# Moving retention's tail between the projections, and the keys in three even column groups

## The chip, the cores and the metric

The kernel runs as one program on the eight cores of one Trainium2 chip, with no data exchanged between the cores. Each core has TensorE (matmuls into PSUM), VectorE (DVE), ScalarE (ACT), GpSimd (POOL) and DMA queues; SyncE (SP) issues most of the transfers. The metric is device time in microseconds of the slowest core.

## The reference

One layer of a streaming encoder. A prompt of 1024 frames is split over the cores in tiles of 128, and each core also takes one of eight running streams with 16 new frames. The model width is 1024, there are 8 heads of 64.

```
a = rms_norm(x, g_pre_mix);  proj = a @ w_in
rq, rk, rv, rg, aq, ak, av, iq, ik, iw = split(proj)
# retention: chunks, decay by distance, a recurrent state over chunks
q, k = rotary(rq), rotary(rk) * 64**-0.5
scores = (q @ k^T) * d_intra;  o = scores @ v + (q * q_dec) @ state
state = g_chunk * state + (k * k_dec)^T @ v
o_ret = silu(rg) * head_norm(o)
# attention on the 256 (prompt) or 68 (sample) best positions of an indexer
score = sum_h w_h * relu(iq_h @ ik^T / 8);  sel = top_k(score)
o_att = softmax(aq @ k_sel^T / 8 + bias) @ v_sel
h = x + rms_norm([o_ret ; o_att] @ w_out)
y = h + rms_norm(relu(rms_norm(h) @ w_up)**2 @ w_down)
```

## The kernel before

Every core holds the 1040 tokens that it needs (eight prompt tiles, the last of them its own, and 16 sample rows), transposed, as a high and a low part (`x_hi_lo`). A product of full precision in the projections is three matmuls of the parts (`three`), eight chunks deep. The weights come as blocks of 128x1024 (512 KB). In the projections a block lands in one of three raw buffers (`w_raw_early`); ScalarE copies its high part into a ring of eight (`split_hi`), and GpSimd, or VectorE for a few blocks (`by_pool`), subtracts to get the low part (`split_lo`). SyncE asks for the raw block b only when the low part of block b-3 is done (`weights_in`). TensorE waits for the low part (`wait_low`). The high part of block b goes to ScalarE when the block that had its place in the ring has been used (`last_use`). Output, up and down weights are used as they land.

The order on each engine is written by hand. TensorE does, after the norms' sums: the indexer's keys `IK` (their first 512 columns early, between x tiles 3 and 4), the values `AV`, spreads of the row scales, indexer queries `IQ`, attention keys `AK` (512, 512 and 16 columns), the indexer's scores, attention queries `AQ`, one gate block, then 18 units `kv` of retention keys and values (9 token tiles for each half of the heads; `rows_by`), each followed by the state update of the unit before it (`state`, 4 small matmuls), then two units of retention queries `rq`, three gates, the scores of attention head 0 (`qk`), retention's transposes, scores, outputs and sums of squares, the sample's attention, 16 spreads of retention's head scales, and attention by pairs of heads: scores, transposes of the probabilities (`turn`), weighing of the values (`weigh_pair`). Then come the output projection and the feed-forward part.

The choice of the 256 best runs beside the projections in 44 steps: 32 bits of a threshold, a classification, 11 steps of rank. A step is a pass of ScalarE over 128x1024 scores (`junk`), a count on VectorE for the sample, and a few VectorE operations on 128x2 that settle the next threshold. `select_plan` and `split_plan` are tables that say in which slot of the order (`("kv", 3)`, `("aq", 1)`) a step or a split stands, on ScalarE, VectorE and GpSimd alike. In a `kv` unit ScalarE keeps the values (`rv_kept`), VectorE rotates the keys (`rot_a`, `rot_b`), GpSimd adds and decays them (`r_dec`), and then TensorE's state update may go. The lines that the steps below speak of are 417 to 426 (splits), 577 (pass), 629 (values kept), 849 to 869 (settling), 996 to 998 (attention query), 1016 to 1019 (rotation), 1223 (gate and query blocks), 1266 (spread), 1374 (state).

## Time and profile before

| | |
|---|---|
| median of three runs | 488.1 us (486.49 to 508.99) |
| profiled execution | 486.45 us |
| its span, slowest core | 484.6 us (cores: 477.8 to 484.6) |
| TensorE busy | 431.7 us (89%) |
| VectorE, ScalarE, GpSimd busy | 223.9, 159.0, 124.2 us |
| HBM read | 60.72 MB |

The span runs from the first to the last instruction of one execution on the slowest core. A row of the trace gives start and duration, the engine, the line of the kernel, the operation and its operands. Ends of matmuls are modelled, so durations of neighbours overlap; the distance of the starts is the pace. "Granted clock" is the share of TensorE's 2.4 GHz that the throttle gave; 0.5 is 1.2 GHz. Idle time of an engine stands in brackets with what ended it.

### The profile page before, as it was taken

The numbers are of one execution on the slowest core, as the hardware profiler recorded it, in microseconds if no ns is written. First come the engines' busy times: TensorE is split into PE (matmuls) and PEld (weight loads), VectorE is DVE, ScalarE is ACT, GpSimd is POOL, SyncE is SP. The second block draws the span as 40 slices with busy tenths as digits, with TensorE's granted clock in tenths as the row PEclk, the third lists the DMA queues.
The fourth block names the chain that finished last, engine by engine and source line by source line (L and its number), as shares of the span: only waits on it lengthen the run. The fifth ranks groups of instructions, "written<-read, shape, count | busy, mean of one in ns | idle before, by whom it ended". The sixth has DMA issues, their size and how long they took to land.

```text
span 484.6 us, 7489 instructions; the slowest of 8 cores (477.8 to 484.6 us)
## 1 busy us (share of the span) xinstructions
PE 431.7 (89%) x2903; PEld 365.6 (75%) x2903; DVE 223.9 (46%) x564; ACT 159.0 (33%) x272; POOL 124.2 (26%) x102
## 2 busy tenths in 40 slices
PE   0299999849889999989988999998799999999993
PEld 0179898529667757767556666798799999999992
DVE  3892356496877767787785225411411111000003
ACT  2662324443465556546611125620311111000000
POOL 3594123532523223424572150000400000000002
PEclk9999879959989999999997557999799999999996
DMA  7772434231401001011126993039567888820001
GB/s 208 203 196 94 126 120 144 81 130 49 158 28 45 1 2 43 6 40 43 45 88 199 270 345 133 1 128 323 193 219 266 263 270 278 266 98 0 1 1 49
DMA packets 23306, 62.44 MB, mean 129 GB/s; under 512 B 4824, under 2 KB 9064, under 8 KB 23272
## 3 DMA queue, kind: packets, MB, share of 16 engines
q1 hardware_dynamic: 21232, 60.37, 38.9%
q10 hardware_dynamic: 2040, 1.60, 1.3%
q8 instruction: 23, 0.38, 0.3%
q14 instruction: 11, 0.09, 0.1%
HBM read 60.72 MB, written 1.24 MB: 128 GB/s over the span
## 4 chain that ended last, share of the span: by engine, by line
issue 38%; DVE 7%; PE 5%; POOL 3%; ACT 2%; DVEq 0%; POOLq 0%; ACTq 0%
DVE way L912 2%; ACT junk L577 1%; PE wide L1236 1%; DVE rank L916 1%; POOL near L762 1%; POOL r_ret L718 1%; POOL r_columns L718 1%; ACT w_hi_lo L421 1%; DVE rot_b L1019 1%; PE wide L1461 1%; PE wide L1463 1%; DVE mask_s L1042 0%; PE wide L1432 0%; PE wide L1266 0%; PE wide L1439 0%
## 5 line engine op out<-in xcount | busy, mean ns | idle before, releaser
L425 POOL TENSOR_TENSOR w_hi_lo<-w_raw_early,w_hi_lo 128x1024 fp32r<-128x1024 f32 x22 | 55.3, 2520 | 54.2 <-ACT w_hi_lo L421 54.2
L1200 PE MATMUL wide<-w_hi_lo,x_hi_lo 128*128 128x512 f32 (+1 forms) x160 | 65.3, 408 | 0.0
L1201 PE MATMUL wide<-w_hi_lo,x_hi_lo 128*128 128x512 f32 (+1 forms) x160 | 63.9, 399 | 0.0
L1202 PE MATMUL wide<-w_hi_lo,x_hi_lo 128*128 128x512 f32 (+1 forms) x160 | 63.8, 399 | 0.0
L1236 PE MATMUL wide<-h_gained,w_raw_mid 128*128 128x144 f32 x384 | 50.5, 295 | 2.9 <-ACT h_gained L685 2.9
L1236 PEld LDWEIGHTS wide<-h_gained,w_raw_mid 128*128 128x128 f32 x384 | 49.5, 197 | 3.4 <-issue 2.5
L718 POOL TENSOR_TENSOR r_columns<-mean_squares,minus_half 128x1 f32<-128x1 f32 (+1 forms) x6 | 3.2, 548 | 182.7 <-DVE mean_squares L1152 182.7
L577 ACT ACTIVATE junk<-score,key 128x1024 bf16<-128x1024 f32 x32 | 36.7, 1147 | 30.2 <-DVE key L864 28.7
L1236 PE MATMUL wide<-f,w_raw_mid 128*128 128x144 f32 x304 | 38.6, 288 | 0.0
L1236 PEld LDWEIGHTS wide<-f,w_raw_mid 128*128 128x128 f32 x304 | 37.6, 190 | 0.1
L1200 PEld LDWEIGHTS wide<-w_hi_lo,x_hi_lo 128*128 128x128 f32 (+1 forms) x160 | 28.3, 177 | 9.6
L1202 PEld LDWEIGHTS wide<-w_hi_lo,x_hi_lo 128*128 128x128 f32 (+1 forms) x160 | 28.2, 176 | 9.5
L1201 PEld LDWEIGHTS wide<-w_hi_lo,x_hi_lo 128*128 128x128 f32 (+1 forms) x160 | 28.2, 176 | 8.3
L1223 PE MATMUL wide<-x_hi_lo,w_hi_lo 128*128 128x288 f32 x96 | 28.4, 377 | 5.5 <-ACT relued L606 3.3
L1185 DVE TENSOR_SCALAR y<-wide,gains 128x144 f32<-128x144 f32 x8 | 2.9, 367 | 62.7 <-ACT sq_y L697 62.7
L1178 DVE SCALAR_TENSOR_TENSOR f_root<-wide,r_pre 128x288 f32<-128x288 f32 x16 | 7.3, 457 | 49.8 <-PE wide L1236 49.8
L741 POOL TENSOR_TENSOR rot_tmp<-rot_a,rot_b 128x256 f32<-128x256 f32 (+1 forms) x18 | 13.3, 737 | 60.3 <-DVE rot_b L1019 60.0
L421 ACT ACTIVATE w_hi_lo<-w_raw_early 128x1024 fp32r<-128x1024 f32 x27 | 27.8, 1045 | 0.0
L1223 PEld LDWEIGHTS wide<-x_hi_lo,w_hi_lo 128*128 128x128 f32 x96 | 20.2, 216 | 7.6 <-ACT relued L606 4.0
L694 ACT ACTIVATE f<-f_root 128x288 f32<-128x288 f32 x16 | 7.1, 443 | 56.6 <-DVE f_root L1178 56.6
L697 ACT ACTIVATE sq_y<-wide 128x144 f32<-128x144 f32 x8 | 2.3, 290 | 62.4 <-PE wide L1236 62.4
L1222 PE MATMUL wide<-x_hi_lo,w_hi_lo 128*128 128x144 f32 x84 | 21.5, 256 | 0.0
(273 smaller groups left out, 860.1 us busy)
## 6 DMA issues: line engine op xcount, KB each, us to landing
w_raw_mid<-in_w_blocks SPq DMA_DIRECT2D x48, 512.0 KB, 5.8
w_raw_early<-in_w_blocks SPq DMA_DIRECT2D x36, 512.0 KB, 3.6
w_raw_late<-in_w_blocks SPq DMA_DIRECT2D x15, 512.0 KB, 5.2
x_in<-in_x_p SPq DMA_DIRECT2D x7, 512.0 KB, 5.4
near<-toeplitz_scratch SPq DMA_DIRECT2D x8, 128.0 KB, 4.9
x_own<-in_x_p SPq DMA_DIRECT2D x1, 512.0 KB, 6.7
barred<-in_barred SPq DMA_DIRECT2D x1, 512.0 KB, 5.0
ramp<-in_ramp ACTq DMA_DIRECT2D x1, 512.0 KB, 3.9
```

The source lines that it names most:

```text
L421: nc.scalar.activation(w[0][:, b % RING], raw(b), ACT.Copy).then_inc(w_hi, 1)
L425: kind.tensor_tensor(w[1][:, b % RING], raw(b), w[0][:, b % RING].bitcast(F32), ALU.subtract).then_inc(w_lo[by_pool(b)], 1)
L577: nc.scalar.activation(junk[:], score[:], ACT.Sign, scale=-1.0, bias=limit, accum_out=c_sum[:, 1:2]).then_inc(sl_act, 1)
L718: power = lambda out, v: nc.gpsimd.tensor_tensor(out, v, minus_half[0:v.shape[0]].broadcast_to(list(v.shape)), ALU.pow)
L741: nc.gpsimd.tensor_tensor(dst[0:n], ra[0:n, i % 2], rb[0:n, i % 2], ALU.add).then_inc(r_rot, 1)
L912: nc.vector.tensor_tensor(way[:], c_sum[:], goal[:, 0, :], ALU.is_ge).then_inc(sl_way, 1)
L1200: nc.tensor.matmul(out, lhs[0], rhs[0], start=first, stop=False)
L1201: nc.tensor.matmul(out, lhs[0], rhs[1], start=False, stop=False)
L1202: return nc.tensor.matmul(out, lhs[1], rhs[0], start=False, stop=last)
L1222: nc.tensor.matmul(out[:, 0:n], lo, parts[:, 0, c], start=False, stop=False)
L1223: mm = nc.tensor.matmul(out[:, 0:2 * n].rearrange("p (k n) -> p k n", k=2), hi, parts[:, :, c], start=starts, stop=stops)
L1236: mm = nc.tensor.matmul(out, raw(b)[:, P * c:P * (c + 1)], src[:, c], start=first and c == 0, stop=last and c == DC - 1)
```

## The change

It does two things. The order behind the attention queries becomes: four gates, the two units of retention queries, the 18 units of keys and values, in the second half with the own tile and the sample first, and between the last of these units the four transposes (`turn_kq`), retention's scores (`ret_scores`), half of its outputs and the scores of attention head 0. What is left of retention stands between the first steps of attention, and its head scales are spread by 8 matmuls of a widened copy in place of 16. The keys of indexer and attention take 352, 352 and 336 columns in place of 512, 512 and 16, and the indexer's first group starts after x tile 2. The plans are rewritten to fit, block 20 and 22 get their low part on VectorE, and the buffers are laid out anew: the raw ring of the later weights has 22 places, and its first 17 blocks are asked for after the last `kv` unit, the tables after the ninth.

```diff
-IK, AV, IQ, AK, AQ, RG_FIRST, R_KV, RQ, RG_REST, OUT, UP, DOWN, BLOCKS = (
-    0, 1, 2, 6, 7, 11, 12, 20, 24, 27, 35, 35 + FF, 35 + 2 * FF)
-RING, RAW_EARLY, RAW_MID, RAW_LATE = 8, 3, 16, 5
+IK, AV, IQ, AK, AQ, RG, RQ, R_KV, OUT, UP, DOWN, BLOCKS = (
+    0, 1, 2, 6, 7, 11, 15, 19, 27, 35, 35 + FF, 35 + 2 * FF)
+RING, RAW_EARLY, RAW_MID, RAW_X, RAW_LATE = 8, 3, 8, 9, 5
...
 def by_pool(b):
 
-    return b in (1, 3, 5, 7, 9) if b < 10 else True
+    return b in (1, 3, 5, 7, 9) if b < 10 else b not in (20, 22)
...
-            ("ix", 6): [13], ("ix", 10): [14], ("ak", 0): [15], ("aq", 0): [16], ("aq", 1): [17], ("aq", 3): [18],
-            ("kv", 3): [19]}
-    for m in range(PAIRS):
-        plan["kv", TILES + 2 * m + 1] = [20 + m]
-        plan["rq", m // 2] = [24, 25] if m < 2 else [26]
+            ("ix", 6): [13], ("ix", 10): [14], ("aq", 1): [15], ("aq", 2): [16], ("aq", 3): [17], ("rq", 0): [18, 19, 20, 21, 22],
+            ("kv", 1): [23], ("kv", 3): [24], ("kv", 5): [25], ("kv", 7): [26]}
...
-    early = CLASSIFY * 2 // 5 + 1
-    slots = [("kv", i) for i in range(early) for _ in range(2 + i % 2 - (i == 0))]
-    slots += [("kv", i) for i in range(early, KV_UNITS) for _ in range(2 + (i == early + 2))]
-    slots += [("rq", 0)] * (SELECT_STEPS - len(slots))
+    slots = [("aq", 3), ("gate", 1), ("gate", 3)] + [("rq", i) for i in range(2) for _ in range(2)]
+    slots += [("kv", i) for i in range(KV_UNITS - 2) for _ in range(2 + (i % 3 == 0))][:SELECT_STEPS - len(slots)]
...
-                elif b == OUT + RAW_EARLY:
-
-                    sp.wait_ge(g_done, PAIRS)
+                elif b == OUT:
+
+                    sp.wait_ge(kv_done, KV_UNITS)
...
+            for m in (1, 3):
+                select(("gate", m))
+            for i in range(2):
+                split(("rq", i))
+                select(("rq", i))
...
-                if k == 3:
-                    pe.wait_ge(x_lo, 4)
-                    columns(bank[5], IK, groups[0]).then_inc(k_done, 1)
+                if k == 2:
+                    pe.wait_ge(x_lo, 3)
+                    columns(bank[5][:, 0:352], IK, key_groups[0]).then_inc(k_done, 1)
...
-            pe.wait_ge(q_raw, PAIRS + 1)
-            gate(0, RG_FIRST)
+            for m in range(PAIRS):
+                if m == 1:
+                    pe.wait_ge(s_copied, 1)
+                else:
+                    pe.wait_ge(q_raw, PAIRS + 1 + 2 * (m - 1 if m else 0))
+                gate(m, RG + m)
...
+            for i in range(KV_UNITS):
+                half, t = unit(i)
+                if i >= 2:
+                    pe.wait_ge(r_a, 2 * (i - 1) if i < 4 else i + 1)
+                rows_by(bank[i % 4][0:rows_of(t)], R_KV + 4 * half, t).then_inc(kv_done, 1)
+                if i >= 1:
+                    state(i - 1)
+                p = i - (KV_UNITS - 7)
+                if 0 <= p < PAIRS:
+                    turn_kq(p)
+                if i == KV_UNITS - 3:
+                    ret_scores()
+                if i == KV_UNITS - 2:
+
+                    pe.wait_ge(sT_kept, 4)
+                    pe.wait_ge(st_kept, 1)
+                    ret_outputs(0)
+                    ret_outputs(1).then_inc(o_done, 1)
+                    pe.wait_ge(r_a, Q_TURNS + KV_UNITS - 2)
+                    qk(0)
```

ScalarE, behind the high part of the last attention query, before the change (`w_hi_lo` is the high part of a weight block, `junk` a selection pass, `ret_values` the values kept of a `kv` unit):

```order
L421 ACTIVATE w_hi_lo<-w_raw_early 128x1024
L617 DMA s_162<-in_s 128x256
L619 DMA ramp<-in_ramp 128x1024
L577 ACTIVATE junk,c_sum<-score,key 128x1024
L629 ACTIVATE ret_values<-wide,row_scale_col 128x256
L577 ACTIVATE junk,c_sum<-score,key 128x1024 x3
L629 ACTIVATE ret_values<-wide,row_scale_col 128x256
```

And at the same place in the changed kernel:

```order
L443 ACTIVATE w_hi_lo<-w_raw_early 128x1024
L599 ACTIVATE junk,c_sum<-score,key 128x1024
L640 DMA s_162<-in_s 128x256
L642 DMA ramp<-in_ramp 128x1024
L599 ACTIVATE junk,c_sum<-score,key 128x1024 x2
L443 ACTIVATE w_hi_lo<-w_raw_early 128x1024 x5
L599 ACTIVATE junk,c_sum<-score,key 128x1024 x7
L656 ACTIVATE ret_values<-wide,row_scale_col 128x256
```

The split of block 17 is followed by three passes, then by the five splits of blocks 18 to 22, then by seven passes before the first values are kept.

TensorE, in the changed kernel, behind the dense matmuls of the last but two, last but one and last `kv` unit (`k_decayed` rows are the state updates; the dense rows between them are left out):

```order
L1454 MATMUL wide<-ret_values,k_decayed 64x64 x4
L1498 MATMUL wide<-kq 128x128 x8
L1505 MATMUL wide<-kq 16x16 x8
...
L1513 MATMUL wide<-sT,ret_values_own 64x128 x2
L1515 MATMUL wide<-kq,state 64x128 x2
L1517 MATMUL wide<-sT_s,ret_values_own 64x16 x2
L1519 MATMUL wide<-kq,s_162 64x16 x2
...
L1560 MATMUL wide<-att_keys_s,aq_s 64x272 x2
L1561 MATMUL wide<-mask_s,fold 128x272
```

Before, these same operations stood in one piece behind all projections:

```order
L1439 MATMUL wide<-kq 128x128 x8
L1445 MATMUL wide<-kq 16x16 x8
L1452 MATMUL wide<-att_keys_s,aq_s 64x272 x2
L1453 MATMUL wide<-mask_s,fold 128x272
L1461 MATMUL wide<-sT,ret_values_own 64x128 x2
L1463 MATMUL wide<-kq,state 64x128 x2
L1465 MATMUL wide<-sT_s,ret_values_own 64x16 x2
L1467 MATMUL wide<-kq,s_162 64x16 x2
```

Retention's scores and its first outputs have moved ahead of the last dense units; the sample's attention stays behind them.

## Rows read from the trace of the kernel before

**Rows 1.** Busy time by stage: stretch, length, PE, PEld, DVE, ACT, POOL, clock, DMA share, GB/s.

```profile
65.40:75.70 10.30, 10.30 (x66) 10.30 (x66) 6.28 (x12) 4.42 (x6) 2.47 (x1) 0.75 0.34 108
...
120.80:248.84 128.04, 123.56 (x625) 88.67 (x623) 97.70 (x334) 71.21 (x119) 47.92 (x47) 0.99 0.15 48
248.84:261.00 12.16, 10.03 (x65) 8.37 (x65) 9.32 (x25) 1.42 (x3) 8.42 (x9) 1.00 0.30 93
261.00:295.50 34.50, 33.91 (x200) 22.54 (x200) 10.54 (x28) 5.46 (x14) 8.21 (x6) 0.51 0.95 298
295.50:318.44 22.94, 20.40 (x236) 17.12 (x235) 10.25 (x38) 14.95 (x20) 0.00 (x0) 0.99 0.01 4
...
343.46:484.60 141.14, 132.78 (x1064) 131.83 (x1064) 16.81 (x35) 12.03 (x31) 4.51 (x7) 0.96 0.47 154
```

**Rows 2.** Waits of TensorE: line, what it waited for, us in total, times, longest.

```profile
PE wide L1374 <- issue: 2.5, 1, 2.5
...
PE wide L1374 <- POOL k_decayed L743: 1.9, 1, 1.9
```

**Rows 3.** Timeline of TensorE, end of the indexer's keys: start, us, the rest.

```profile
59.50 0.40 PE L1202 MATMUL wide<-x_hi_lo,w_hi_lo 128*128 128x512 f32 x1
59.73 0.17 PE L1200 MATMUL wide<-x_hi_lo,w_hi_lo 128*128 128x16 f32 x1
...
62.33 3.08 PE L1266 MATMUL wide<-ident,row_scale_col 128*128 128x128 f32 x18
```

**Rows 4.** Timelines of VectorE, TensorE and GpSimd at the start, one after the other.

```profile
20.35 1.21 DVE L807 TENSOR_TENSOR x_hi_lo<-x_gain,x_hi_lo 128x1024 fp32r<-128x1024 f32 x1
...
24.76 0.79 PE L1200 MATMUL wide<-x_hi_lo,w_hi_lo 128*128 128x512 f32 x1 [0.76 <-DVE x_hi_lo L807]
...
26.21 0.63 PE L1200 MATMUL wide<-x_hi_lo,w_hi_lo 128*128 128x512 f32 x1
26.64 0.63 PE L1201 MATMUL wide<-x_hi_lo,w_hi_lo 128*128 128x512 f32 x1
...
29.88 3.39 POOL L425 TENSOR_TENSOR w_hi_lo<-w_raw_early,w_hi_lo 128x1024 fp32r<-128x1024 f32 x1
```

**Rows 5.** Timelines between the attention queries and the first state.

```profile
118.66 0.40 PE L1223 MATMUL wide<-x_hi_lo,w_hi_lo 128*128 128x288 f32 x1 [0.27 <-DVE att_queries L996]
...
120.49 4.84 POOL L425 TENSOR_TENSOR w_hi_lo<-w_raw_early,w_hi_lo 128x1024 fp32r<-128x1024 f32 x2 [2.88 <-ACT w_hi_lo L421]
...
120.95 2.11 DVE L956 TENSOR_TENSOR queries_lo<-att_queries,queries_hi 128x128 fp32r<-128x128 f32 x1 [0.38 <-ACT queries_hi L611]
122.98 2.38 DVE L957 COPY aq_s<-att_queries 128x16 f32<-128x16 f32 x1
...
127.21 0.31 DVE L998 SCALAR_TENSOR_TENSOR att_queries<-att_queries,row_scale 128x144 f32<-128x144 f32 x1
127.89 0.29 DVE L956 TENSOR_TENSOR queries_lo<-att_queries,queries_hi 128x128 fp32r<-128x128 f32 x1 [0.38 <-ACT queries_hi L611]
...
134.52 1.15 ACT L577 ACTIVATE junk<-score,key 128x1024 bf16<-128x1024 f32 x1 [1.44 <-DVE key L864]
...
136.38 1.15 ACT L577 ACTIVATE junk<-score,key 128x1024 bf16<-128x1024 f32 x1 [0.62 <-DVE key L864]
```

**Rows 6.** The page's costliest groups: the high parts, busy us, mean ns.

```profile
L421 ACT ACTIVATE w_hi_lo<-w_raw_early 128x1024 fp32r<-128x1024 f32 x27 | 27.8, 1045 | 0.0
```

**Rows 7.** Timeline of ScalarE: values kept of key/value units 9 to 13.

```profile
185.50 0.47 ACT L629 ACTIVATE ret_values<-wide,row_scale_col 128x256 f32<-128x256 f32 x1
...
192.36 0.45 ACT L629 ACTIVATE ret_values<-wide,row_scale_col 128x256 f32<-128x256 f32 x1
...
199.02 0.46 ACT L629 ACTIVATE ret_values<-wide,row_scale_col 128x256 f32<-128x256 f32 x1
...
205.93 0.45 ACT L629 ACTIVATE ret_values<-wide,row_scale_col 128x256 f32<-128x256 f32 x1
...
214.29 0.45 ACT L629 ACTIVATE ret_values<-wide,row_scale_col 128x256 f32<-128x256 f32 x1
```

**Rows 8.** TensorE's groups by form from 284 to 291.3 us: the spreads.

```profile
L1266 PE MATMUL wide<-ident,r_ret 128*64 128x128 f32 x16 | 5.5, 448 | 0.0
L1266 PE MATMUL wide<-ident,r_ret 16*64 16x16 f32 x16 | 3.1, 274 | 0.0
```

568 lines of the change are left out of this document (317 added, 251 removed).

## The prediction

> **What bounds the kernel now.** I read the busy time by stage first [rows 1]. TensorE works nearly without a pause from the first key projection to the end: 123.56 of 128.04 us in the stretch of the gate, key/value and query projections of retention (120.80 to 248.84), 33.91 of 34.50 in the retention tail (261.00 to 295.50), 132.78 of 141.14 in the feed-forward part. No transfer ends a wait of TensorE after the start; the waits of TensorE in the projections are two, 2.5 us at the first state update and 1.9 us at the one of the threshold's classification [rows 2]. So time is won only by less TensorE time, by a faster TensorE clock, or by fewer waits. The last columns of rows 1 show the largest reserve: in the 34.50 us of the tail the granted clock is 0.51, which is 1.2 of 2.4 GHz, with the engine busy. At full clock the 33.91 us would be 17.3.
>
> **Part A, even column groups.** A weight block against 512 token columns moves on every 0.23 us, and the 16 columns of the sample take 24 matmuls from 59.73 to 62.33, 2.60 us [rows 3]. A set of keys is thus 24 x (0.233 + 0.233 + 0.108) = 13.8 us. For 352 columns the trace has no row; between 0.108 (16 columns) and 0.233 (512) I take the column time plus what the 512 have over theirs (352/2.4 GHz + 0.02 = 0.167; 336: 0.160), so 24 x (0.167 + 0.167 + 0.160) = 11.9, 1.9 less. The bound from above is a straight line between 16 and 512 (0.193), which makes 13.7 and gains nothing. The attention keys have the gain whole: -1.9.
>
> For the indexer's keys it is smaller. Their first group starts with three x tiles, when the low half of tile 2 is done (20.35 + 1.21 = 21.6), not at 24.76, but the values behind it wait for the low half of weight block 1, which GpSimd ends at 29.88 + 3.39 = 33.3 in either kernel [rows 4]. So the head start is idle time. What moves behind 33.3 is 24 x 160 columns, and the two later groups are 24 x 0.327 = 7.85 where 24 x 0.341 = 8.2 was: -0.3. Two effects of the clock stand against each other. In before the indexer's query projections behind the narrow group, 65.40 to 75.70, have a mean granted clock of 0.75 [rows 1], which is half of them at 1.2 GHz, about 2.5 us lost; without the narrow group I take this away. But TensorE now stands nearly idle for 5 us before 33.3, and it starts at half clock after an idle time: its first matmuls at 24.76 were spaced 0.43 us where 0.23 is full speed, for 4.5 us [rows 4]. Repeated at 33.3 this costs 2.1. A: -1.9 - 0.3 - 2.5 + 2.1 = **-2.6** (-6 to 0).
>
> **Part B, what stands before the first retention projection.** In before one gate follows the four attention queries and the keys/values start at once, since their blocks 12 to 15 have long been split. Now four gates come first (118.66 + 4 x 2.1 = 127.0, the pace of a gate block), and then the queries of retention, which need blocks 15 to 18. Block 18 is split where the order of ScalarE has it: behind the split of 17 and behind three selection passes. I follow this chain from the fourth attention query on VectorE. In before it is scaled at 127.21, because two low halves on GpSimd from 120.49 (4.84 us) held VectorE up: a 128x128 subtract took 2.11 us and a copy of 16 columns 2.38, while the same subtract one query later took 0.29 [rows 5]. The new plan puts blocks 15, 16, 17 at queries 1, 2, 3, again in the midst of these. From the scaled query on: high half and split of 17 on ScalarE 0.35 + 1.05; pass 0 1.35 and its settling on VectorE 0.75; pass 1 beside two gates (1.6), a count (0.5) and a settling (0.7); pass 2 1.35; high half of 18 1.05; low half on GpSimd 2.45. Sum 11.2 us (a pass with its settling is 1.86 where nothing else stands between, 134.52 to 136.38 [rows 5]; the split's high half is 1045 ns [rows 6]). With the scaled query at 127.2 and 1.2 us of low half 17 against the first settling, block 18 is ready at 139.6; with nothing held up at all the two operations are 4.0 shorter, the scaled query comes at 123.2 and the block is there at 134.4. TensorE, ready at 127.0, waits 7.4 to 12.6 us. I take 11, nearer to the upper end, since the trace shows the hold-up where GpSimd and VectorE meet. After such an idle time I take a start at 1.2 GHz like that of rows 4 again, a little shorter, +1.8. B: **+12.8** (9.2 to 14.4).
>
> The Trainium skill, SBUF — State Buffer, section "Who interferes with whom", says that a VectorE operation with two SBUF inputs and a GpSimd operation that reads SBUF exclude each other, and the second waits for the whole first. The 2.11 us against 0.29 agree. By that rule alone the wait is 12.6 us and B 14.4; without any exclusion 7.4 and 9.2.
>
> **Part C, the waits inside the projections.** In before these are 2.5 and 1.9 us [rows 2], and the clock of 0.99 over 128.04 us [rows 1] is 1.3 us more: 5.7. In after ScalarE cannot pass block 22 before about 7 us after block 18 (raw blocks come through three landing buffers, each freed by the low half three before), then seven selection passes stand before the first values are kept. That puts the first key rotation about 2 us behind the state that needs it: +2.3. From there the selection must keep pace. The distance from one kept value tile to the next in before is 6.86 for two passes and a split (185.50 to 192.36), 6.66 for three passes (192.36 to 199.02), 8.36 with the classification (205.93 to 214.29) [rows 7]; two passes are one 1.86 less, 4.8. TensorE's unit is 128.04 less the 5.7, over 20, 6.1. Now units 1, 3, 5, 7 have a split, every third has three passes, unit 10 the classification; with a reserve of some 2.3 us the excess, unit by unit, is 2.4, and 0.5 for the sample's state and the kq copies in between. C: 2.3 + 2.9 - 5.7 = **-0.5** (-3 to +8, if every unit were as late as the classified one).
>
> **Part D, the tail.** From 248.84 to 318.44 are 69.6 us in before, with 10.03 + 33.91 + 20.40 = 64.3 busy and, at full clock, 10.0 + 17.3 + 20.4 = 47.7 us of work [rows 1]. Of the 16 spreads of the head scales eight vanish for two wide copies on VectorE: all are 5.5 + 3.1 us of busy rows at half clock, partly one over the other [rows 8], so eight are about 1.8 at full. Left: 45.9. About 14 of this (three gates, the transposes, scores, half of the outputs, head 0) now stands among the projections, which surround it with dense work, so I price it at full clock. The rest, 32 us, comes behind the last projection, with waits of 3.3: for logits 2 and 3 behind the two ungated outputs, for the wide copies, for the first kept probabilities. Its start is again small and half-height matmuls. In before the clock fell at about 261 with TensorE busy and came back at 295.5, behind the first pair of head scores [rows 1]. I take 12 us at half clock, +6. New length 45.9 + 3.3 + 6 = 55.2. D: **-14.4** (-20.4 if the clock holds, -2 if it stays low to the end of attention's first half as in before).
>
> Hidden or free: the output weights now wait for the last projection, 17 blocks of 0.52 MB at the 298 GB/s of 261.00 to 295.50 [rows 1], 30 us, under a tail of 41; if it were 30, they would begin to cost. The mask and bias tables are asked for after the ninth unit, ahead of nine more. The ring of 22 for 24 weight blocks is covered, since the feed-forward part takes 154 GB/s on the mean [rows 1].
>
> **Sum.** -2.6 + 12.8 - 0.5 - 14.4 = -4.7. The profiled execution took 486.45 (span 484.6); the median of the three shown is 488.1 and the lowest 486.49. Forecast 486.45 - 4.7, about **481.8 us**: a large gain at the tail, most of which is given back by a wait that the new order makes.
>
> **Rivals.** (1) *The wait is short and the tail stays warm.* B at 9.2 or less (9 if the selection passes slip by) and D at -20.4: -2.6 + 9.2 - 0.5 - 20.4 = -14.3, 472 us. For it: from 295.50 to 318.44 TensorE was idle for 2.5 us in all and the clock stayed at 0.99 [rows 1]. Against: it fell at 261 without any gap. Chance 0.28. The Trainium skill, TensorE: Matmul & The Clock Gate, section "HAM oscillation — how this bites in real kernels", tells of the clock falling in idle gaps between bursts; by that alone the tail, which has none beyond 2 us, stays at full clock and the result is 6 us lower than forecast. The fall at 261 speaks against it. (2) *Slower: the selection falls behind.* It starts its fourth pass some 12 us later than now while 41 of 44 are left. If each of the 16 units is bound by ScalarE and VectorE at 6.9 us (a unit with a split) rather than 6.1, C is +11, and with D at -8, because a late mask delays the logits, the sum is -2.6 + 12.8 + 11 - 8 = +13, 499 us. It decides from 6.6 us a unit on. For it: every distance of rows 7 is above 6.1. Against: they are from the busiest units, and one with two passes and no split is 4.8. Chance 0.14. (3) *Nothing to be seen*: D near -10 because the clock stays low behind the last projection, 486 us; it is part of my own case's upper half.
>
> **Chances.** My case 0.58, 474 to 490; rival 1 0.28; rival 2 0.14. The border of faster by over 2% (about what a measurement of this kernel can tell from no change) is 476.7, which rival 1 passes and the low end of mine. Range for 8 in 10: 471 to 494. Faster 0.34, same 0.55, slower 0.11.
>
> **What would show it.** In the waits of TensorE of the changed kernel: one of 8 to 13 us before the first query projection of retention, released by GpSimd's low half, is B right; none above 3 us is B wrong. By stage: clock 1.0 through the projections; 0.5 for about 12 us behind the last one is D right. Between kept value tiles no distance beyond 9 us. The clock at 64 to 70 and at 33 to 38 settles A. The forecast is wrong if the order of ScalarE lets block 18 pass earlier than I read, or if the lag of the selection grows through the units.

## The result and the profile after

The changed kernel takes 494.84 us (median of four, 493.25 to 517.05) where the kernel before takes 487.3 beside it: a ratio of 1.0152, 95% interval 1.0104 to 1.0201. It is slower by 1.5%; 481.8 was forecast. The profiled execution took 493.25 us with a span of 491.3 on core 7 (cores 486.3 to 491.3). Some executions of any of these kernels take some per cent longer, on one disturbed die or on both; ratios and readings leave these out, and where too few others were left, no ratio is given.

Where the path stands, on the two profiled cores (6 before, 7 after) and by what the forecast's terms make of it:

| | before | after | difference | forecast |
|---|---|---|---|---|
| first attention query | 107.96 | 109.78 | +1.8 | -2.6 |
| first dense unit of retention | 120.72 | 140.48 | +19.8 | +14.7 |
| end of the last dense unit | 248.84 | 278.55 | +29.7 | +23.7 |
| first output matmul | 315.04 | 321.79 | +6.7 | -4.7 |
| end of the span | 484.6 | 491.3 | +6.7 | -4.7 |

(The forecast's second row is -2.6, three gates of 2.1 and a wait of 11; the third adds 1.8 for the start, -0.5, and 7.7 us of moved work.)

The changed kernel by stage, core 7; the columns are those of [rows 1]:

```profile
21.30:27.70 6.40, 6.38 (x28) 6.29 (x28) 6.40 (x5) 4.55 (x7) 5.02 (x3) 1.00 0.83 199
27.70:33.00 5.30, 0.03 (x1) 0.03 (x1) 5.30 (x4) 3.77 (x4) 5.30 (x4) 0.94 0.67 199
33.00:52.70 19.70, 19.70 (x92) 19.46 (x93) 5.93 (x8) 3.35 (x5) 7.12 (x5) 0.50 0.18 59
...
71.30:90.80 19.50, 19.50 (x139) 19.29 (x138) 14.33 (x23) 8.31 (x13) 7.66 (x4) 1.00 0.41 126
128.50:140.50 12.00, 0.02 (x1) 0.05 (x1) 9.73 (x31) 7.72 (x11) 4.85 (x3) 0.62 0.49 142
140.50:278.50 138.00, 133.38 (x696) 95.79 (x696) 91.48 (x326) 66.84 (x113) 43.44 (x49) 0.97 0.16 41
278.50:282.00 3.50, 3.50 (x27) 2.39 (x26) 2.38 (x8) 1.09 (x3) 1.69 (x2) 0.94 0.70 250
282.00:302.00 20.00, 20.00 (x112) 13.83 (x110) 8.74 (x30) 6.61 (x12) 7.68 (x8) 0.50 0.96 315
302.00:321.80 19.80, 18.59 (x187) 15.90 (x186) 8.64 (x30) 9.65 (x13) 0.00 (x0) 0.91 0.28 98
```

TensorE is idle from 27.7 to 33, and then works on the values at a granted clock of 0.50 for 19.7 us. In the kernel before the values had 1.00 from 33.3 to about 50. The tail runs at 0.50 from 282 to 302. And there is one idle stretch of 12 us before the projections of retention. The waits of TensorE, as in [rows 2]:

```profile
PE wide L1276 <- POOL w_hi_lo L447: 12.0, 1, 12.0
...
PE wide L1324 <- POOL w_hi_lo L447: 5.3, 1, 5.3
...
PE wide L1454 <- POOL k_decayed L778: 3.1, 4, 1.4
...
PE wide L1454 <- issue: 1.6, 1, 1.6
```

The two last rows are the waits at the state updates: 4.7 us in all, 4.4 before [rows 2].

**The profiled core is not the typical one.** The same places on all eight cores, read from each core's timeline of TensorE (median of cores; the tail is from the start of the last dense matmul to the first output matmul):

| | before | after |
|---|---|---|
| first attention query | 105.3 | 110.9 |
| first dense unit | 118.6 | 141.8 |
| last dense matmul | 246.2 | 279.7 |
| first output matmul | 312.8 | 318.6 |
| tail, shortest to longest | 62.7 to 66.8 (median 66.6) | 37.0 to 43.6 (median 38.8) |

In the kernel before, the clock of 0.75 at the indexer's queries [rows 1], which the forecast took for a cost of the narrow column group, is there on cores 3, 6 and 7 only, and core 6 is the slowest; the other five have the same narrow group. So the loss at the front is 5.6 us on the median core and hides as 1.8 in a comparison of slowest cores. And in the tail two of eight cores are longer than the median, core 2 by 2.3 and core 7 by 4.8 us; core 7 sets the time of the program. Below, "median core" is always this reading.

### The profile page after: what moved, and what is told of

It reads as the page before. It is cut to its first block, busy times and chain, and to the rows that moved or that the text cites. A ratio compares the mean times of both kernels' runs of the same rounds, so it can differ in the third digit from the quotient of the medians.

```text
span 491.3 us, 7478 instructions; the slowest of 8 cores (486.3 to 491.3 us)
## 1 busy us (share of the span) xinstructions
PE 427.6 (87%) x2887; PEld 369.5 (75%) x2887; DVE 222.8 (45%) x576; ACT 159.6 (32%) x274; POOL 118.6 (24%) x102
## 4 chain that ended last, share of the span: by engine, by line
issue 35%; PE 14%; DVE 2%; POOL 2%; ACT 0%; POOLq 0%; DVEq 0%
PE wide L1276 3%; PE wide L1278 3%; PE wide L1277 3%; PE wide L1312 1%; PE wide L1454 1%; POOL r_columns L753 1%; PE wide L1477 1%; PE wide L1342 0%; PE wide L1490 0%; POOL r_ret L753 0%; PE wide L1515 0%; PE wide L1572 0%; PE wide L1513 0%; DVE y L1268 0%; DVE h L1242 0%
## 5 line engine op out<-in xcount | busy, mean ns | idle before, releaser
L1276 PE MATMUL wide<-w_hi_lo,x_hi_lo 128*128 128x512 f32 (+1 forms) x160 | 66.2, 414 | 12.0 <-POOL w_hi_lo L447 12.0
L1277 PE MATMUL wide<-w_hi_lo,x_hi_lo 128*128 128x512 f32 (+1 forms) x160 | 64.5, 403 | 0.0
L1278 PE MATMUL wide<-w_hi_lo,x_hi_lo 128*128 128x512 f32 (+1 forms) x160 | 64.5, 403 | 0.0
L447 POOL TENSOR_TENSOR w_hi_lo<-w_raw_early,w_hi_lo 128x1024 fp32r<-128x1024 f32 x20 | 48.7, 2440 | 59.7 <-ACT w_hi_lo L443 59.7
L599 ACT ACTIVATE junk<-score,key 128x1024 bf16<-128x1024 f32 x32 | 36.8, 1149 | 34.2 <-DVE key L913 32.4
L1276 PEld LDWEIGHTS wide<-w_hi_lo,x_hi_lo 128*128 128x128 f32 (+1 forms) x160 | 28.7, 180 | 22.1 <-issue 12.5
L1312 PE MATMUL wide<-h_gained,w_raw_x 128*128 128x144 f32 x288 | 38.5, 297 | 2.9 <-ACT h_gained L720 2.9
L1312 PEld LDWEIGHTS wide<-h_gained,w_raw_x 128*128 128x128 f32 x288 | 37.5, 198 | 3.4 <-issue 2.5
L1278 PEld LDWEIGHTS wide<-w_hi_lo,x_hi_lo 128*128 128x128 f32 (+1 forms) x160 | 28.6, 179 | 9.7
L1277 PEld LDWEIGHTS wide<-w_hi_lo,x_hi_lo 128*128 128x128 f32 (+1 forms) x160 | 28.8, 180 | 8.7
L1261 DVE TENSOR_SCALAR y<-wide,gains 128x144 f32<-128x144 f32 x8 | 2.9, 368 | 62.7 <-ACT sq_y L732 62.7
L776 POOL TENSOR_TENSOR rot_tmp<-rot_a,rot_b 128x256 f32<-128x256 f32 (+1 forms) x18 | 13.2, 733 | 73.8 <-DVE rot_b L1071 73.5
L1324 PE MATMUL wide<-w_hi_lo,x_hi_lo 128*128 128x256 f32 (+1 forms) x72 | 25.9, 439 | 5.3 <-POOL w_hi_lo L447 5.3
L443 ACT ACTIVATE w_hi_lo<-w_raw_early 128x1024 fp32r<-128x1024 f32 x27 | 27.8, 1047 | 5.2 <-DMA w_raw_early<-in_w_blocks 5.2
L1299 PE MATMUL wide<-x_hi_lo,w_hi_lo 128*128 128x288 f32 x96 | 25.7, 354 | 3.3 <-ACT relued L629 3.3
L1312 PE MATMUL wide<-f,w_raw_mid 128*128 128x144 f32 x224 | 28.3, 287 | 0.0
L1312 PEld LDWEIGHTS wide<-f,w_raw_mid 128*128 128x128 f32 x224 | 27.7, 190 | 0.0
L1324 PEld LDWEIGHTS wide<-w_hi_lo,x_hi_lo 128*128 128x128 f32 (+1 forms) x72 | 18.6, 261 | 5.5 <-POOL w_hi_lo L447 5.4
```

Of the source, the lines that this page charges most:

```text
L443: nc.scalar.activation(w[0][:, ring_slot(b)], raw(b), ACT.Copy).then_inc(w_hi, 1)
L447: kind.tensor_tensor(w[1][:, ring_slot(b)], raw(b), w[0][:, ring_slot(b)].bitcast(F32), ALU.subtract).then_inc(w_lo[by_pool(b)], 1)
L599: nc.scalar.activation(junk[:], score[:], ACT.Sign, scale=-1.0, bias=limit, accum_out=c_sum[:, 1:2]).then_inc(sl_act, 1)
L776: nc.gpsimd.tensor_tensor(dst[0:n], ra[0:n, i % 2], rb[0:n, i % 2], ALU.add).then_inc(r_rot, 1)
L1276: nc.tensor.matmul(out, lhs[0], rhs[0], start=first, stop=False)
L1277: nc.tensor.matmul(out, lhs[0], rhs[1], start=False, stop=False)
```

## The experiments

### The front: what the even column groups do

**Part A alone.** The kernel before with nothing changed but the column groups, the start of the first one, and the buffer and waits that go with them; the first of the edits is

```diff
-                if k == 3:
-                    pe.wait_ge(x_lo, 4)
-                    columns(bank[5], IK, groups[0]).then_inc(k_done, 1)
+                if k == 2:
+                    pe.wait_ge(x_lo, 3)
+                    columns(bank[5][:, 0:352], IK, key_groups[0]).then_inc(k_done, 1)
```

> The kernel before with part A alone: both sets of keys in 352, 352 and 336 columns, the indexer's first group behind x tile 2; the order behind the attention queries is the old one. Theory 1 (idle TensorE costs the clock of the values): TensorE idles from about 27.7 to 33, the values run at a granted clock of 0.5 for about 19 us and take 28.5 us in place of 20.8; the two later groups, the indexer's queries and the attention keys give 1.4 + 2.4 + 2.3 us back, so the first attention query starts at about 109.8 in place of 107.96 and the total is 1.5 to 2.5 us over the kernel before. Rival (the terms of the forecast): 2.6 us under it.

Measured: ratio 1.0182 (1.0147 to 1.0217). The first attention query comes at 111.3 on the median core (105.3 before), the first output matmul at 319.6 (312.8). Its stages at the front (core 3) are those of the changed kernel:

```profile
28.60:33.40 4.80, 0.37 (x6) 0.29 (x4) 4.80 (x4) 3.28 (x4) 4.80 (x3) 0.78 0.65 200
33.40:53.00 19.60, 19.60 (x92) 19.36 (x93) 5.97 (x8) 3.35 (x5) 7.02 (x5) 0.50 0.17 59
```

The part that was forecast to gain 2.6 us costs by itself as much as the whole change does (the two intervals overlap). Both theories were too low: my +1.5 to +2.5 was still read from the slowest cores.

**The idle stretch filled.** The changed kernel with 18 matmuls that nobody reads, behind the first group:

```diff
+                if k == 3:
+                    for _ in range(18):
+                        nc.tensor.matmul(bank[6], xx[0][:, 0, 0:P], w[0][:, ring_slot(IK), 0:512], start=True, stop=True)
```

> The changed kernel with 18 more matmuls (128x128 against 512 columns, written to a PSUM bank that nothing has used yet, never read) behind the first indexer group, so that TensorE works from 21.3 to about 33. Theory 1 (the idle stretch of 5.3 us costs the clock): the values keep a granted clock of 1.0 at least to 45, end at about 54 in place of 61.5, and the kernel is 6 to 8 us faster than the changed one: about 486. Rival 2 (the early start with three x tiles or the narrower groups cost the clock, not the idle time): the values stay at 0.5 and the time stays at 493 or above.

Its stages (core 4):

```profile
21.70:27.90 6.20, 6.19 (x27) 6.19 (x27) 6.20 (x5) 4.32 (x7) 4.82 (x3) 1.00 0.87 212
27.90:33.40 5.50, 4.53 (x21) 3.63 (x22) 5.50 (x5) 3.98 (x5) 5.50 (x4) 1.00 0.71 187
33.40:53.00 19.60, 19.60 (x174) 19.24 (x175) 6.00 (x8) 3.36 (x5) 8.64 (x5) 0.93 0.47 131
```

In the same 19.6 us the trace has 174 matmuls where it had 92. The first attention query comes at 102.7 on the median core in place of 110.9, the first output matmul at 310.8 in place of 318.6. The two executions that count took 487.0 and 491.5 us (493.25 to 495.18 unfilled); there is no ratio. More work, and 8 us less up to the output projection: the idle stretch is the cause, and neither the widths nor the early start.

**A shorter idle stretch, and none.** First the same widths with the first group behind x tile 3 (`k == 3` in the first diff, on the changed kernel):

> The changed kernel with its 352, 352 and 336 columns, but the indexer's first group behind x tile 3, as in the kernel before, so that it starts at about 24.2 and ends at about 31; TensorE then idles for 2 to 3 us before the values in place of 5.3. Theory 1 (a long idle stretch costs the clock): the values run at 1.0 from 33.3 and the first attention query comes at 102 to 104 on the median core (changed kernel 110.9); the kernel 6 to 8 us faster than the changed one. Rival (any group too short to reach up to the values costs it): values at 0.5, first attention query at 110 to 111, no gain.

Measured: ratio 1.0178 (1.0137 to 1.0219), first attention query 111.0 on the median core. No gain; the rival's outcome. Its timeline of TensorE (core 5: start, duration, the rest) shows why:

```profile
28.30 0.49 PE L1277 MATMUL wide<-x_hi_lo,w_hi_lo 128*128 128x352 f32 x1
...
29.13 0.33 PE L1278 MATMUL wide<-x_hi_lo,w_hi_lo 128*128 128x352 f32 x1
...
34.63 0.39 PE L1324 MATMUL wide<-w_hi_lo,x_hi_lo 128*128 128x256 f32 x1 [3.62 <-POOL w_hi_lo L447]
35.02 0.33 PE L1324 MATMUL wide<-w_hi_lo,x_hi_lo 128*128 128x256 f32 x1
...
36.27 0.52 PE L1324 MATMUL wide<-w_hi_lo,x_hi_lo 128*128 128x256 f32 x1
```

The group had come to full speed (0.16 us from one matmul to the next), TensorE then idled for 3.6 us, began the values at full speed, and a microsecond later fell to 1.2 GHz (0.52 us for what took 0.33), where it stayed for about 20 us. Over the eight cores the idle stretch before the values is 2.5 to 3.7 us long here and 5.0 to 5.9 in the changed kernel, and the clock falls on each of them; it is at most 1.1 us in the kernel before and 1.4 in the filled run, and on no core does the clock fall before 48 us. What lies between 1.4 and 2.5 us no run shows.

Then the indexer's keys in 512, 264 and 264 columns, the attention's still even, so that the first group is long enough to reach the values and no group is narrow:

```diff
+        ik_groups = [slice(0, 512), slice(512, 776), slice(776, TOK)]
...
-                if k == 2:
-                    pe.wait_ge(x_lo, 3)
-                    columns(bank[5][:, 0:352], IK, key_groups[0]).then_inc(k_done, 1)
+                if k == 3:
+                    pe.wait_ge(x_lo, 4)
+                    columns(bank[5], IK, ik_groups[0]).then_inc(k_done, 1)
```

> The changed kernel with the indexer's keys in 512, 264 and 264 columns and the first group behind x tile 3 as in the kernel before; the attention keys stay even. No narrow group and no long idle time before the values. Theory 1: values at full clock from 33.3 (20.8 us), later groups 2 x 24 x 0.13 = 6.2 us, queries of the indexer at full clock (7.9 us): 8 to 9.5 us faster than the changed kernel, 484 to 485. Rival 2 (the clock of the values falls for another reason, such as the weight block that GpSimd splits): no gain, 493.

Measured: 0.9944 (0.9912 to 0.9976) of the kernel before, so 10 us under the changed kernel's 1.0152. First attention query 100.5 on the median core. The values keep the full clock, on core 7:

```profile
33.50:48.00 14.50, 14.49 (x126) 14.34 (x126) 6.00 (x8) 3.35 (x5) 8.64 (x5) 1.00 0.35 119
```

This is the change as it should have been made at this place.

### The wait before the queries of retention

ScalarE in the changed kernel, as in [rows 5]: high halves of weights (L443) and selection passes (L599). The first row is block 17:

```profile
129.00 1.04 ACT L443 ACTIVATE w_hi_lo<-w_raw_early 128x1024 fp32r<-128x1024 f32 x1
129.94 1.14 ACT L599 ACTIVATE junk<-score,key 128x1024 bf16<-128x1024 f32 x1
...
132.98 1.15 ACT L599 ACTIVATE junk<-score,key 128x1024 bf16<-128x1024 f32 x1 [1.81 <-DVE key L906]
...
135.66 1.15 ACT L599 ACTIVATE junk<-score,key 128x1024 bf16<-128x1024 f32 x1 [1.44 <-DVE key L913]
...
136.81 2.93 ACT L443 ACTIVATE w_hi_lo<-w_raw_early 128x1024 fp32r<-128x1024 f32 x3
143.75 1.06 ACT L443 ACTIVATE w_hi_lo<-w_raw_early 128x1024 fp32r<-128x1024 f32 x1 [4.00 <-DMA w_raw_early<-in_w_blocks]
```

Block 18 is the first of the three at 136.81; its low half ends at 140.4 and TensorE goes on at 140.48, as forecast. Four runs took this chain apart.

**The old slots of blocks 15 to 18.**

```diff
-            ("aq", 1): [15], ("aq", 2): [16], ("aq", 3): [17], ("rq", 0): [18, 19, 20, 21, 22],
+            ("ak", 0): [15], ("aq", 0): [16], ("aq", 1): [17], ("aq", 3): [18], ("rq", 0): [19, 20, 21, 22],
```

> The changed kernel with the splits of weight blocks 15 to 18 back in the slots that they had before (15 at the first attention key group, 16, 17, 18 at attention queries 0, 1, 3), so that block 18 stands ahead of three selection passes on ScalarE. Theory 1 (the wait of 12.0 us before the first retention query projection is block 18's place behind the passes and behind the held-up attention queries): the wait falls to 0 to 3 us, the half clock behind it goes, and the kernel is 9 to 13 us faster, 481 to 484. Rival 2 (the selection is what is late, and TensorE then waits for it in the key and value units): the wait goes and comes back as waits at the state updates, the gain is under 5 us.

Measured: 1.016 (1.0092 to 1.0228), nothing gained. The waits of TensorE in this run:

```profile
PE wide L1454 <- issue: 6.7, 1, 6.7
...
PE wide L1276 <- POOL w_hi_lo L447: 2.8, 1, 2.8
```

The wait of 12.0 is down to 2.8 (3.4 on the median core), and 6.7 us stand at the first state update instead. Rival 2 holds. It was not a clean undo either: the ring's places are counted anew from block 15 on, so block 15 takes the place of the second attention query's weights and its split held ScalarE up for 2.5 us, which made the keys late.

**Block 18 alone, ahead of the passes.**

```diff
-            ("aq", 3): [17], ("rq", 0): [18, 19, 20, 21, 22],
+            ("aq", 3): [17, 18], ("rq", 0): [19, 20], ("rq", 1): [21, 22],
```

> The changed kernel with only the split of weight block 18 moved: on ScalarE it stands right behind the split of 17, ahead of three selection passes, and the splits of 21 and 22 stand behind two of the four passes that follow. Blocks 15 to 17 keep their slots, so nothing stalls in front of them. Theory 1 (the wait of 12.0 us is block 18's place behind the passes): block 18's low half ends at about 135 in place of 140.4, the wait is 6 to 7 us, the first values are kept some 8 us earlier because ScalarE no longer idles for raw blocks 21 and 22 while passes stand behind them, and the kernel is 6 to 10 us faster than the changed one: 483 to 487. Rival 2 (the selection is late in any case and takes the gain back at the state updates, as in the run with the old slots): under 2 us.

Measured: 1.0073 (1.0042 to 1.0104), on a chip where the kernel before took 495.7 us. On the median core the last dense matmul comes 166.4 us behind the first attention query (168.7 in the changed kernel). The row of waits names why it is no more:

```profile
PE wide L1276 <- POOL w_hi_lo L447: 13.0, 2, 6.6
```

The wait fell to 6.4 and a second of 6.6 came before the first key/value unit: on GpSimd block 21's low half now stood behind the rotation of the first queries. That second wait was my doing, and the size of the gain in this run is not that of block 18.

**The splits spread over the passes**: 18 stays behind 17, 19 and 20 stand each behind a pass of the gates, 21 and 22 behind the next two.

```diff
-            ("ix", 6): [13], ("ix", 10): [14], ("aq", 1): [15], ("aq", 2): [16], ("aq", 3): [17], ("rq", 0): [18, 19, 20, 21, 22],
+            ("ix", 6): [13], ("ix", 10): [14], ("aq", 1): [15], ("aq", 2): [16], ("aq", 3): [17, 18], ("gate", 1): [19], ("gate", 3): [20], ("rq", 0): [21, 22],
```

> The changed kernel with the splits of blocks 18 to 22 spread over the selection passes: 18 behind 17, 19 and 20 each behind a pass of the gates, 21 and 22 behind the next two; GpSimd's low half of 21 no longer stands behind the rotations of the first queries, which in the run before it (block 18 alone moved) made a second wait of 6.6 us before the first key/value unit. Theory 1: the first wait is 6.4 us as in that run, the second is gone, and no wait above 1 us comes at the first states because the passes start earlier: the last dense matmul comes 7 to 9 us earlier than in the changed kernel (median core 279.7), 271 to 273; against the kernel before, a ratio of 0.998 to 1.003. Rival: the seven passes before the first kept values make TensorE wait 4 us or more at the first state, so that the gain is 3 us, as with block 18 alone (ratio 1.007).

Measured: 1.0122 (1.0091 to 1.0153). The second wait is 2.4 to 3.1 us, 2.0 to 3.6 come at the first state, and 166.2 us lie between the first attention query and the last dense matmul (cores 0, 1 and 4 to 7). Closer to the rival, and slower than both outcomes had it.

**The low halves of 15 to 17 on VectorE.**

```diff
-    return b in (1, 3, 5, 7, 9) if b < 10 else b not in (20, 22)
+    return b in (1, 3, 5, 7, 9) if b < 10 else b not in (15, 16, 17, 20, 22)
```

> The changed kernel with the low halves of weight blocks 15, 16 and 17 on VectorE (1.2 us each) in place of GpSimd (2.4 us each); the order of splits and passes is unchanged. Theory 1 (two VectorE operations of the third query take 2.1 and 2.4 us only because GpSimd works on a low half at the same time): they take 0.3 and 0.2 us, the fourth scaled query comes 2 to 3 us earlier, block 18's low half too, and the wait before the first retention query projection is 9 to 10.5 us in place of 12.0. The later gain is small, as the selection binds behind it: 0 to 2 us. Rival (the hold-up is VectorE's own, from its queue): the two stay at 2 us each and the wait is 12 or longer.

In the changed kernel, then in this run, the subtract and the copy of the third attention query on VectorE:

```profile
123.70 2.07 DVE L1008 TENSOR_TENSOR queries_lo<-att_queries,queries_hi 128x128 fp32r<-128x128 f32 x1 [0.38 <-ACT queries_hi L634]
125.69 2.35 DVE L1009 COPY aq_s<-att_queries 128x16 f32<-128x16 f32 x1
```

```profile
127.78 0.29 DVE L1008 TENSOR_TENSOR queries_lo<-att_queries,queries_hi 128x128 fp32r<-128x128 f32 x1 [0.38 <-ACT queries_hi L634]
127.99 0.17 DVE L1009 COPY aq_s<-att_queries 128x16 f32<-128x16 f32 x1
```

The hold-up is gone, so it was GpSimd's, as the forecast had read from [rows 5]; the wait is 10.9 us and the ratio 1.0122 (1.008 to 1.0163). The first state then waits 3.7 us.

What the four have in common is a time at which ScalarE keeps the first values: 54.4 us behind the first attention query in the changed kernel, 53.8, 52.7, 52.9 and 53.4 with the old slots, with block 18 moved, with the splits spread and with VectorE's low halves (median cores). And TensorE waits about as long in all up to the first state update, wherever the waits stand: 13.7 us, then 13.4, 12.9, 11.4 and 12.9. In the changed kernel ScalarE stands idle for 4.0 us in front of block 21, which is asked for only when block 18's low half is done at 140.4 (the last row of its timeline above), and seven passes come behind block 22; even with block 18 moved, the seventh pass ends only a microsecond before the first values. So taking away the wait in front of the queries uncovers this chain, and block 18, the spread splits and VectorE's low halves bring 2 us each up to the last dense matmul, not 6 to 10. That the passes are what holds the time is read from the order of ScalarE; no run moved them. None of the four ratios is clear of the changed kernel's 1.0152: block 18's interval touches its interval, the others overlap it.

### The tail

**The kernel before, with dense work in its tail.** Twenty matmuls whose results are overwritten, four at each of five places, of which the first is:

```diff
+                if p == 0:
+                    for _ in range(4):
+                        nc.tensor.matmul(b, kT[0][:, 0:P], kT[0][:, 0:512], start=True, stop=True)
                 for k, src in enumerate((rot, qd)):
```

> The kernel before with 20 dense matmuls more (128x128 against 512 columns of the attention keys, results overwritten) in retention's tail: four each ahead of the transposes, the scores, the two halves of the outputs and the sums of squares; 4.7 us of work at full clock. Theory 1 (the tail of the kernel before falls to half clock on every core because its own matmuls are too short and too few, so dense work among them keeps the clock): granted clock 1.0 from 261 to 290 on most cores, tail (last dense projection unit to first output projection, 66.6 us on the median core) 52 to 58, the kernel 8 to 14 us faster. Rival (the low clock there has another cause, such as what the eight cores do together): the clock stays 0.5 and the kernel is 5 to 9 us slower.

Measured: 1.0002 (0.9984 to 1.0021), tail 64.2 us. The clock was 1.00 through the places with added work (a fall of 3 us on two cores apart), and fell between 275 and 279, 1.5 to 3.4 us behind the last added matmul, to 0.50 until 289 to 294. (The expectation of the next run puts this fall at 290; that was misread.) Neither outcome as written: the cause holds, and the gain was given back where the added work ends. So twelve more, ahead of the second head's scores and of the spreads:

> The kernel before with 32 dense matmuls more in retention's tail: the 20 of the first filled run and four each ahead of the second head's scores and of the two halves of the spreads; 7.5 us of added work. In the first filled run the clock held from 258 to 288 and fell at 290, and the time did not change. Theory 1: now it holds to the end of attention, the tail is 33.5 / 2 or so shorter and 7.5 longer: 57 to 60 us on the median core in place of 66.6, the kernel 5 to 8 us faster than the kernel before. Rival: the fall only moves again, tail 64 to 67, no difference.

The tail of the kernel before is in [rows 1] with a clock of 0.51; here (core 2):

```profile
258.00:293.00 35.00, 34.10 (x245) 22.86 (x244) 10.93 (x30) 6.90 (x16) 8.70 (x7) 0.95 0.95 273
293.00:315.00 22.00, 19.46 (x221) 16.41 (x221) 11.08 (x40) 14.96 (x20) 0.00 (x0) 1.00 0.22 80
```

Five of the eight cores have no fall at all in this tail. The same rows settle a rival that no expectation names: the half clock of both kernels goes with the heaviest transfers of the kernel (DMA share 0.95 in [rows 1], 0.96 in the changed one). Here the share is 0.95 too, and the clock stays up, so the transfers alone do not bring the fall.

Measured: 0.9964 (0.9944 to 0.9985), tail 62.3 on the median core, with 32 x 0.233 = 7.5 us of added work in it. Without that it is 54.8, so by this estimate the clock costs the old tail 11.8 us. The forecast had 16.6 (33.91 less 17.3). The expectation of this run made the same error.

**The changed kernel, six dense matmuls behind the last unit.**

```diff
+            for _ in range(6):
+                nc.tensor.matmul(bank[0], kT[0][:, 0:P], kT[0][:, 0:512], start=True, stop=True)
             ret_squares(0)
```

> The changed kernel with six more dense matmuls (128x128 against 512 columns of the attention keys, into a bank that is overwritten next, never read), 1.4 us of work, between the sample's scores and the sums of squares at 280. Theory 1 (the engine falls to half clock because the stretch behind the last dense unit is weak): no core falls before 295, the slowest core gains up to 5 us less 1.4 of added work, 488 to 490. Rival (which core falls hangs on more than this stretch): two or so of eight cores still fall and the time is 493 to 495.

Measured: 1.0106 (1.0066 to 1.0145), tail 37.0 on the median core and 40.1 at most; no core shows less than 1.00 from 280 to 299, and three fall for 3 to 7 us behind that. In the changed kernel it was 43.6 at most, with two cores at half clock from 282. The intervals of the two ratios overlap, so the gain in time is not shown by this run alone.

**The short matmuls ahead of the last unit.** `s_qk` and `ret_squares(0)` moved from behind the last dense unit to in front of it:

> The changed kernel with the sample's attention scores and the sums of squares of retention's first half (3 us of short matmuls) ahead of the last key/value unit instead of behind it. In the changed kernel's profile the clock fell at 281.8, 3.3 us behind the last dense matmul and in the midst of these, on two of eight cores, which are the two longest; it stayed at 0.5 for 21 us. Theory 1 (the short matmuls directly behind the dense work bring the fall): no core shows 0.5 between 280 and 300, and the slowest core is 3 to 5 us shorter, 489. Rival (the fall comes from whatever follows, the half-height and short matmuls of outputs and transposes): as many cores as now fall, somewhat later, and the time is within 2 us of the changed kernel.

Measured: 1.0241 (1.0178 to 1.0304), the slowest kernel of all. The last dense matmul comes 3 us later on the median core, since the moved work now stands ahead of it, but the tail is no shorter for it: 39.0 on the median core, and 44.7 on core 1, where the clock was at 0.54 on the mean from 290 to 320. All eight cores fall, for 3 to 27 us. The short matmuls directly behind the unit are not what makes it fall.

### What is left when both are mended

**The kernel before with mended keys** (512, 264, 264 and 352, 352, 336), in its old order:

> The kernel before with the indexer's keys in 512, 264 and 264 columns (first group where it was, behind x tile 3) and the attention's keys in 352, 352 and 336; the old order behind the attention queries. It tells what the new order of retention is worth once the keys are mended. Theory 1 (the clock of the values is what the even groups cost): the first attention query starts at 100 to 101 on the median core in place of 105.3, and the first output projection at 307 to 309: ratio 0.988 to 0.992. The same columns in the changed order gave 307.4 there, so if this is so the new order of retention with its wait brings nothing over the old. Rival: the even groups help the old order less, since it has another bound behind them (ratio 1.0).

Measured: 0.9938 (0.9908 to 0.9968). The new order with the same keys had 0.9944 (0.9912 to 0.9976). As it is planned, the new order of retention brings nothing: what it gains in the tail, its plan of splits and passes gives back. 2.3 us are left on the median core (first output matmul 307.4 with the new order, 309.7 with the old), and they are lost in the program's time, since the clock falls in the new tail of two cores (42.2 and 43.7 us).

**The keys and block 18 in the changed kernel:**

> Both mends together: the indexer's keys in 512, 264 and 264 columns with the first group behind x tile 3, and block 18's split ahead of the passes. If the two are independent the gains add: 9 to 10 us of the one and 6 to 10 of the other, 473 to 478, so 1.5 to 3% faster than the kernel before. If the earlier start only makes the wait for block 18 or for the selection longer, no more than the better of the two: 482.

Measured: 0.9876 (0.9812 to 0.994), first output matmul 304.6 on the median core, 2.8 us ahead of the keys alone; the interval touches theirs. The same keys with the splits spread over the passes:

> The splits spread as in the run beside it, and the indexer's keys in 512, 264 and 264 columns with the first group behind x tile 3. If the gains add: first output projection on the median core at about 300 (changed kernel 318.6, kernel before 312.8), ratio to the kernel before 0.975 to 0.982. If the wait for block 18 grows by what is gained in front of it: 0.988 as with block 18 alone.

had no ratio, and is left open.

**Keys, spread splits and VectorE's low halves together:**

> The changed kernel with all three mends: the indexer's keys in 512, 264 and 264 columns behind x tile 3, the splits of blocks 18 to 22 spread over the selection passes, and the low halves of blocks 15 to 17 on VectorE. Expected first output projection on the median core 302 to 304 (kernel before 312.8), ratio to the kernel before 0.975 to 0.985. If the selection takes the gains behind the projections back: 0.988 to 0.995, as with the keys alone.

Measured: 0.9907 (0.9877 to 0.9937), first output matmul 305.0 on the median core; but one core of eight has a tail of 43.6 us where the others have 37.2 to 38.8. The gains add on the median core (305.0, against 307.4 with the keys alone) and are lost on one; the ratio is not clear of that of the keys alone (0.9944).

**The same with the six matmuls behind the last unit:**

> The kernel with all three mends, and six more dense matmuls (1.4 us) between the sample's scores and the sums of squares behind the last unit. Theory 1 (the slowest core is the one whose clock falls there): no core shows a clock under 0.9 in the ten microseconds behind that place, the longest tail is 40 us or less in place of 43.6, and the time is 1 to 3 us under the three mends alone: ratio to the kernel before 0.984 to 0.989. Rival (the added work costs on every core what it saves on one, or the clock falls later in place of there): 0.990 to 0.993.

Measured: 478.58 us, 0.9828 (0.9802 to 0.9855). Its tail on core 5, the slowest:

```profile
269.50:306.50 37.00, 33.85 (x328) 26.27 (x327) 19.28 (x68) 17.21 (x28) 9.38 (x9) 1.00 0.76 246
```

All eight cores have a tail of 37.0 us at a clock of 1.00, and their spans lie within 472.3 and 476.7. It beats both kernels, by 1.7% and by 3%, and the six matmuls, which add 1.4 us of work, are worth 0.8% over the run without them.

## Why the prediction was wrong

The forecast was 4.7 us faster, and the kernel is 6.7 slower. Two steps failed: the last term of part A, the price of the idle stretch (2.1 us forecast, 7.7 measured), and the two terms of part D on the clock of the tail (16.6 us to win where 11.8 are there, and 12 us at half clock where the slowest core has 24). The waits of parts B and C were read rightly and sized within 1.5 us.

**Part A, forecast -2.6, measured +1.8 on the profiled cores and +5.6 on the median core.** The step that failed is its last term, "its first matmuls at 24.76 were spaced 0.43 us ... for 4.5 us. Repeated at 33.3 this costs 2.1". The start from rest is one thing and the fall behind an idle stretch another: the values ran at half clock for 19.7 us and took 28.55 us in place of 20.82, 7.7 more. The Trainium skill, TensorE: Matmul & The Clock Gate, section "HAM oscillation — how this bites in real kernels", warns of gaps of TensorE in front of work for this reason. The trace agrees with it here: TensorE idle from 27.7 to 33.0, the clock at 0.50 from 33 on. The prediction cited this section for the tail, where there was no gap, and not for the gap that the change made. The rest of A was near in size: matmuls of 352 columns start 0.161 us apart where 0.167 was taken; the attention keys gave 2.3 (1.9), the indexer's later groups 0.6 (0.3), and its queries took 7.9 us in place of 10.3 (2.4 for 2.5). The last of these is luck of the core: the slow clock that the forecast laid to the narrow group was there on three cores of eight, so there is no such gain on the other five.

**Part B, forecast +12.8, measured +14.1.** The wait is 12.0 us, within 7.4 to 12.6 (11 was taken), released by the low half of block 18. The start behind it cost 2.1: the first 12 dense matmuls took 4.94 us, where 12 at full clock take 2.80. The members of the chain are shown one by one by the runs above: GpSimd's hold-up of VectorE, and block 18's place behind the passes. What the forecast treats as a price of its own in part C, the seven passes in front of the first values, turns out to be the next limit behind the same wait, which is why mending the wait brings so little.

**Part C, forecast -0.5, measured -0.8.** The projections take 138.1 us against 128.1; 8.6 of it is moved work (7.7 was counted) and 2.1 the start. The first state waits 1.6 us (2.3 was forecast), all of them 4.7, and the clock falls once at 234, for 3.4 us.

**Part D, forecast -14.4, measured -8.4 on the core that sets the time, -13.2 on the median core** (43.2 or 38.8 us of tail, with 14.6 us of gates and moved work, against 66.2 or 66.6). Two terms were off. "At full clock the 33.91 us would be 17.3" is wrong: the short matmuls of this tail don't run twice as fast at twice the clock. The outputs of one pair of heads, at half clock before (1.90 us from one pair's start to the next) and at full clock after (1.13):

```profile
267.80 0.69 PE L1461 MATMUL wide<-sT,ret_values_own 128*64 128x128 f32 x4
...
269.70 0.69 PE L1461 MATMUL wide<-sT,ret_values_own 128*64 128x128 f32 x4
270.32 0.69 PE L1463 MATMUL wide<-kq,state 64*64 64x128 f32 x4
270.94 0.40 PE L1465 MATMUL wide<-sT_s,ret_values_own 16*64 16x16 f32 x4
```

```profile
268.80 0.39 PE L1513 MATMUL wide<-sT,ret_values_own 128*64 128x128 f32 x4
269.12 0.43 PE L1515 MATMUL wide<-kq,state 64*64 64x128 f32 x4
269.49 0.29 PE L1517 MATMUL wide<-sT_s,ret_values_own 16*64 16x16 f32 x4
...
269.93 0.44 PE L1513 MATMUL wide<-sT,ret_values_own 128*64 128x128 f32 x4
```

The filled run puts it at 11.8 us for the old tail in place of 16.6. And the 12 us at half clock behind the last unit were 17 and 24 on two of eight cores and 3 to 7, later in the tail, on the rest; the metric is the slowest. On the median core the two errors nearly cancel, which is luck and not a right reading.

The misses are 4.4 (A), 1.3 (B), -0.3 (C) and 6.0 (D) us, 11.4 in all: 481.8 forecast, 493.25 measured. Rival 1, a short wait and a warm tail, got the tail of six cores right and the wait wrong. Rival 2, the selection that falls behind, came near in time (499) by a mechanism that did not happen: from the first to the last kept values are 107.7 us before and 115.3 after, and 8.6 us of moved work stand in between.

**What stays open.** What decides which core's clock falls in the tail is not found: TensorE is busy, the same instructions run on all eight, two fall. The filled runs show that dense work there prevents it, and the run with the short matmuls ahead of the last unit shows that these alone are not its cause. The plan of 44 passes that would keep the first values from being late was not tried. Nor was the old order with mended keys and a filled tail; its two ratios, 0.9938 and 0.9964, multiply to 0.990 as an estimate, so what the new order is worth in the best run's 0.9828 is 0.7% by this estimate and not shown.

## What to carry to other kernels

Starting work earlier is worth nothing if it only moves an idle stretch to a place in front of the next long stage: TensorE idle for 2.5 to 3.7 us cost 7 to 8 us in the stage behind it, and matmuls that nobody reads in the gap, or a group that is simply long enough to reach the next stage, gave it back. When a wait is taken away, look for what the released engine reaches next, here the seven passes ahead of the first kept values. And read the stages on all cores before explaining the slowest one: two thirds of the front's loss (5.6 us, read as 1.8) and the fact that only two cores fell in the tail were invisible in a comparison of one core with one core.

## What the runs showed of the hardware

- After an idle stretch of 2.5 to 5.9 us ahead of the values, the granted clock went to 0.50 and stayed there for 20 to 24 us, through dense work without a pause. It did so on all eight cores, in each of the nine kernels profiled that had the stretch. In the ten other kernels, where it was at most 1.4 us, no core fell before 48 us.
- At the start of the kernel the matmuls come to full pace after 3.6 us (the run behind x tile 3), 4.3 (the changed kernel) and 4.8 us (the kernel before) of dense work.
- The granted clock of the rows is not the whole truth: in the changed kernel it reads 1.00 from 21.3 to 27.7, while the matmuls of 352 columns are 0.29 us apart until 25.6, which is 1.2 GHz, and 0.16 behind that.
- With TensorE busy and next to no idle time, short and half-height matmuls let the clock fall on every core in the old tail (0.50 to 0.61 from 268 to 290) and early on two of eight in the new one. A DMA share of 0.95 beside a clock of 0.95 in the filled tail shows that the transfers alone are not the cause.
- The short matmuls of the tail's outputs gain a factor of 1.7 from the full clock, not 2: 1.90 us against 1.13 for one pair of heads.
- Added work made kernels faster: 18 matmuls in front of the values (8 us less up to the output projection on the median core, no ratio), 32 in the old tail (0.9964, 0.9944 to 0.9985), and six behind the last unit of the best kernel (0.9828 in place of 0.9907).
